# RG-LRU gates of a hybrid trunk: the decay by an exponential in place of a reciprocal

**Profile.** One profiled execution on the slowest core, in us unless ns is written; L12 is line 12 of the kernel. 1 busy time (PEld: TensorE's weight loads), 2 busy tenths in 40 slices (PEclk: granted clock), 3 DMA queues, 4 the chain that ended last, 5 costly groups with the idle time before them and its releaser, 6 DMA issues. The chain is left out here.

```text
span 4736.6 us, 59682 instructions
## 1 busy us (share of the span) xinstructions
PE 3245.1 (69%) x21986; PEld 1908.1 (40%) x21986; DVE 3076.3 (65%) x8034; ACT 1159.3 (24%) x3203; POOL 1425.4 (30%) x1298
## 2 busy tenths in 40 slices
PE   7899984677677764489999764677677664444443
PEld 4455552445455442144455431445455442112111
DVE  2443067885864587687854696976964588685554
ACT  2123012332421222223521222232521222122111
POOL 0000003323233334322332324333333334444442
PEclk8999996778788776589999876778788876556555
DMA  8333328989999999968999978989999999999998
GB/s 323 141 135 110 98 72 339 366 316 355 373 401 412 419 383 371 400 258 320 360 371 366 353 281 356 370 323 411 390 415 409 419 394 364 421 421 405 421 421 342
DMA packets 279855, 1610.78 MB, mean 340 GB/s; under 512 B 56411, under 2 KB 61329, under 8 KB 112525
## 3 DMA queue, kind: packets, MB, share of 16 engines
q0 software_dynamic: 184320, 1342.26, 70.4%
q1 hardware_dynamic: 65808, 255.49, 14.5%
q10 hardware_dynamic: 29436, 9.24, 0.8%
HBM read 1597.63 MB, written 7.91 MB: 339 GB/s over the span
## 5 line engine op out<-in xcount | busy, mean ns | idle before, releaser
L527 POOL DMA_INDIRECT ring<-in_peer_uv,units x1280 | 1422.2, 1111 | 3276.6 <-PE psum L922 2347.8
L1810 DVE SCALAR_TENSOR_TENSOR ring<-ring,hrow 128x1024 f32<-128x1024 f32 x1280 | 1544.9, 1223 | 810.7 <-DMA ring<-in_peer_uv,units 796.9
L922 PE MATMUL psum<-ring,diag 128*32 128x256 f32 x10240 | 938.2, 498 | 1222.5 <-ACT diag L1255 1209.7
L540 PE MATMUL psum<-hT,wslot 128*128 128x384 f32 (+1 forms) x4224 | 1286.4, 462 | 17.6 <-issue 8.0
L922 PEld LDWEIGHTS psum<-ring,diag 128*32 128x32 f32 x10240 | 325.3, 132 | 1752.5 <-ACT diag L1255 1435.5
L540 PEld LDWEIGHTS psum<-hT,wslot 128*128 128x128 f32 x4224 | 848.1, 205 | 448.7 <-issue 108.5
L1296 ACT ACTIVATE gel<-hid 128x2 f32<-128x2 f32 x640 | 129.3, 202 | 1631.4 <-DVE ring L1810 1599.9
L1255 ACT ACTIVATE diag<-pick,wgt 128x32 f32<-128x32 f32 x1280 | 338.7, 312 | 736.5 <-DVE wgt L1818 627.6
L540 PE MATMUL psum<-region,wslot 128*128 128x384 f32 (+1 forms) x1536 | 451.8, 450 | 13.6 <-DVE region L1650 9.2
L540 PEld LDWEIGHTS psum<-region,wslot 128*128 128x128 f32 x1536 | 297.9, 198 | 161.5 <-issue 24.8
L1818 DVE TENSOR_TENSOR wgt<-gel,units 128x2 f32<-128x2 f32 x640 | 100.5, 157 | 160.6 <-ACT gel L1296 150.6
(11 more groups left out here) (250 smaller groups left out, 2933.3 us busy)
## 6 DMA issues: line engine op xcount, KB each, us to landing
wslot<-in_w_tiles SPq DMA_DIRECT2D x360, 512.0 KB
ring<-in_w_modt SPq DMA_DIRECT2D x24, 2048.0 KB, 8.9
ring<-in_peer_uv,units POOLq DMA_INDIRECT x1280
wslot<-in_w_gate SPq DMA_DIRECT2D x32, 128.0 KB
region<-in_states_t SPq DMA_DIRECT2D x16, 256.0 KB
region<-in_states_n SPq DMA_DIRECT2D x16, 256.0 KB
out_new_ssd_sample<-region ACTq DMA_DIRECT2D x16, 256.0 KB
xT<-in_x_t SPq DMA_DIRECT2D x1, 2560.0 KB, 8.9
```

What stands on the lines that cost most here:

```text
L527: pool.indirect_dma_start(ring[:, n, :], None, table, bass.IndirectOffsetOnAxis(ap=units[:, s % 2, block, 0, quad:quad + 1].bitcast(U32), ...
L540: last = pe.matmul(out, wslot[:, n % SLOTS, k * P:(k + 1) * P], src(k), start=k == 0, stop=k == KT - 1)
L922: last = pe.matmul(psum[c * BLOCK:(c + 1) * BLOCK, block % 2, block // 2 * 256:(block // 2 + 1) * 256], diag[:, n, :], ring[:, n, D + c * ...
L1810: dve.scalar_tensor_tensor(out=ring[:, n, 0:D], in0=ring[:, n, 0:D], scalar=1.0, in1=hrow[:, e % 2, :], op0=ALU.mult, op1=ALU.mult, accum_ ...
```

**Timings so far.**

| | before |
|---|---|
| time, median of 3 | 4742.3 us (4737.82 to 4742.53) |
| time of the profiled execution | 4738.38 us |
| its span | 4736.6 us |
| PE busy | 3245.1 us (69%) |
| DVE busy | 3076.3 us (65%) |
| ACT busy | 1159.3 us (24%) |
| POOL busy | 1425.4 us (30%) |
| moved by DMA | 1610.78 MB, mean 340 GB/s |
| L1627 DVE RECIPROCAL | 32 instructions, 68.6 us |

**Computes.**

```python
def rglru(xb, h0, wa, ba, wx, bx, lam):
    ...
    r = jax.nn.sigmoid(jnp.einsum('blnd,nde->blne', xblk, wa)... + ba)
    i = jax.nn.sigmoid(jnp.einsum('blnd,nde->blne', xblk, wx)... + bx)
    log_a = -LRU_C * r * jax.nn.softplus(-lam)          # LRU_C = 8
    a = jnp.exp(log_a)
    u = jnp.sqrt(-jnp.expm1(2.0 * log_a)) * (i * xf)
    h[t] = a[t] * h[t-1] + u[t]                          # lax.scan
    ...

def peer(h, wq, k1, k2, u, v):
    ... # top 16 of 128 x 128 keys for each of 8 heads: expert indices e, gates g
    act = jax.nn.gelu(jnp.einsum('td,tkd->tk', hx, u[ex])) * gx
    return jnp.einsum('tk,tkd->td', act, v[ex])
```

**Patch.** With t = tanh(log_a / 2), the kernel before forms the decay a = (1+t)/(1-t) and the input factor sqrt(-t)/(1-t) with a reciprocal on VectorE. Now t goes to the buffer of the root, and ScalarE computes a = exp(log_a) from the gate tanh in a further activation, with a constant `lam2` made once. Since 1/(1-t) = (1+a)/2, VectorE multiplies by (1+a) and the factor 1/2 sits under the root as 0.25. The reciprocal, the pass that makes 1-t and the pass that makes a are gone from VectorE. The last product on VectorE now waits for the exponential (`lr_e`), and ScalarE waits for its own tanh before it overwrites R.

```diff
@@ setup
         lamH = sb("lamH", [P, DEPTH, KT])
+        lam2 = sb("lam2", [P, DEPTH, KT])
...
-                self.rec = room(26 * N, N)
@@ ScalarE, lru_stage
                         act.wait_ge(S["lr_q"], at("lr_q", r, k))
-                        act.activation(q, q, ACT.Sqrt).then_inc(S["lr_root"], 1)
+                        act.activation(q, q, ACT.Sqrt, scale=0.25).then_inc(S["lr_root"], 1)
                     if 1 <= i < 9:
                         k = i - 1
-                        R, I, Gl = (lay.lru[2 * n + k % 2] for n in (0, 1, 3))
+                        R, I, Q, Gl = (lay.lru[2 * n + k % 2] for n in range(4))
...
                         act.wait_ge(S["gates_read"], at("gates_read", r, 2 * k))
-                        act.activation(R, R, ACT.Tanh, scale=lamH[:, l, k:k + 1], bias=lamH[:, l, k:k + 1]).then_inc(S["lr_t"], 1)
+                        act.activation(Q, R, ACT.Tanh, scale=lamH[:, l, k:k + 1], bias=lamH[:, l, k:k + 1]).then_inc(S["lr_t"], 1)
+                        act.wait_ge(S["lr_t"], at("lr_t", r, k))
+                        act.activation(R, R, ACT.Exp, scale=lam2[:, l, k:k + 1], bias=lam2[:, l, k:k + 1]).then_inc(S["lr_e"], 1)
                         act.activation(Gl, bank(3 + k % 2)[:, 0:lay.N], ACT.Gelu_apprx_tanh).then_inc(S["lr_g"], 1)
@@ VectorE, lru_stage
                         dve.wait_ge(S["lr_t"], at("lr_t", r, k))
-                        st(dve.tensor_scalar(lay.rec, A, -1.0, 1.0, ALU.mult, ALU.add))
-                        dve.tensor_scalar(Q, A, -1.0, 1e-30, ALU.mult, ALU.max).then_inc(S["lr_q"], 1)
-                        settle()
-                        st(dve.reciprocal(lay.rec, lay.rec))
+                        dve.tensor_scalar(Q, Q, -1.0, 1e-30, ALU.mult, ALU.max).then_inc(S["lr_q"], 1)
+                        dve.wait_ge(S["gates_read"], at("gates_read", r, 2 * k + 1))
                         st(dve.scalar_tensor_tensor(X, X, 1.0, lay.lx[:, k, :], ALU.add, ALU.mult))
                         settle()
-                        st(dve.scalar_tensor_tensor(A, A, 1.0, lay.rec, ALU.add, ALU.mult))
-                        st(dve.tensor_tensor(X, X, lay.rec, ALU.mult))
+                        dve.wait_ge(S["lr_e"], at("lr_e", r, k))
+                        st(dve.scalar_tensor_tensor(X, A, 1.0, X, ALU.add, ALU.mult))
@@ VectorE, setup
+                st(dve.tensor_scalar(lam2[:].rearrange("p l k -> p (l k)"), lam, -4.0, None, ALU.mult))
+                settle()
                 dve.tensor_scalar(lam, lam, -2.0, None, ALU.mult).then_inc(U["vectors"], 1)
```

More of the change, by code:

```diff
@@ L171 @@
        "zth": 8, "zg": 8, "zsq": 8, "z_sum": 8, "zmean": 1, "zroot": 1,
-       "gates_read": 16, "lr_t": 8, "lr_g": 8, "lr_q": 8, "lr_root": 8, "lr_fin": 8,
+       "gates_read": 16, "lr_t": 8, "lr_e": 8, "lr_g": 8, "lr_q": 8, "lr_root": 8, "lr_fin": 8,
        "mg": 16, "m1": 8, "m2": 8, "merged": 8, "x_new": 8,
```

**Forecast.** VectorE was taken to pace the gathers in regions 1 to 3 until the DMA does at 421 GB/s, and ScalarE to pace region 0. The terms -24 + 6, about -18 us, gave 4724 us, range 4694 to 4741 us.

**After the run.** Change in run time: -0.42%.

| | before | after |
|---|---|---|
| time, median of 7 | 4742.53 us (4737.82 to 4745.9) | 4722.3 us (4717.11 to 4731.76) |
| time of the profiled execution | 4738.38 us | 4722.3 us |
| its span | 4736.6 us | 4720.6 us |
| DVE busy | 3076.3 us | 2994.4 us |
| ACT busy | 1159.3 us | 1187.9 us |

The ratio is 0.9958, with a 95% interval of 0.9948 to 0.9969: about 20 us faster, which is a quarter of the 82 us that VectorE lost in busy time.

What follows compares the result with a forecast made beforehand.

Steps and rivals of the forecast that it cites:

- The cause: RG-LRU stages of regions 1 to 3: VectorE, busy 77 of 85, 90 of 100 and 92 of 100 us, paces the gathers.
- The sizes on VectorE: Regions 1 to 3: VectorE loses 2.4 us per 256-wide block and about 3.2 us at width 384, 64 us in all.
- ScalarE's cost in region 0: Region 0, where ScalarE sets the pace: eight exponentials of about 0.65 us with their waits lengthen the stage by 6 us.
- The table loads: ScalarE: exponential shares tanh's table; first blocks of regions 1 to 3 may add six loads of 1.3 us, mostly in idle time.
- The step that failed: Regions 1 to 3: DMA paces next; at 421 GB/s windows shrink by 29 us in all, some 80% taken, 24 us.
- The sum: Whole kernel: 24 us gained in regions 1 to 3 and 6 us lost in region 0, about -18 us.
- The rival: Every block pays another 1.3 us table load, region 0 grows 16 us, DMA returns 5 us: 4753 us; slower by over 0.2%: 0.07.

**Why the prediction was right, and which of its steps was not.**

**The cause.** The kernel became 20 us faster because VectorE, busy 95 to 97% of the time, paced the expert gathers in the RG-LRU stages of regions 1 to 3 (the three that run beside gathers), and three of its passes a block went away there. When a reciprocal that nobody reads was put back on VectorE in these regions, last in its step, the kernel took 4738.97 us against 4739.07 us before (ratio 0.9998): the gain was gone. That reciprocal gives back some 48 us of VectorE's time; the little that the stages still saved, 12.4 us between their scans, was balanced by what the change costs in region 0.

**The sizes on VectorE** were nearly right. The forecast was 2.4 us for a 256-wide block and 3.2 us for a 384-wide one. A 256-wide block's opening passes ran 3.14 us before (3402.52 to 3405.66) and 1.00 us after (3396.24 to 3397.24): 2.1 us. The forecast added durations, but neighbouring passes overlap (one reciprocal ran from 3389.27 to 3391.01 us and the next pass began at 3390.93). A 384-wide block lost the 3.2 us (4.5 to 1.4 us, medians of region 2). That makes some 60 us in regions 1 to 3, where 64 were forecast.

**ScalarE's cost in region 0** (the stage ahead of the first gather) had the right sign and mechanism. The forecast was 6 us. ScalarE is full there (51.13 of 52 us busy after), and TensorE waits for its GELUs. Its period for a block, by the square roots at 385.83 and 393.17 us, is 7.34 us; before it was 6.60 us:

```profile
382.11 0.52 ACT L1141 ACTIVATE region<-region 128x384 f32<-128x384 f32 x1
...
388.71 0.52 ACT L1141 ACTIVATE region<-region 128x384 f32<-128x384 f32 x1
```

The difference, 0.74 us, is the exponential with its wait: 5.9 us in eight blocks. The matmuls wait for the delayed GELU (rows of the changed kernel's timeline: start, duration, engine, instruction, idle before it):

```profile
384.57 5.43 PE L540 MATMUL psum<-hT,wslot 128*128 128x384 f32 x16 [0.61 <-ACT region L1157]
385.83 0.52 ACT L1141 ACTIVATE region<-region 128x384 f32<-128x384 f32 x1
386.38 1.28 ACT L1151 ACT_TABLE_LOAD   x1
387.67 0.58 ACT L1151 ACTIVATE region<-psum,vec 128x384 f32<-128x384 f32 x1
...
391.91 5.43 PE L540 MATMUL psum<-region,wslot 128*128 128x384 f32 x16 [1.91 <-ACT region L1157]
393.17 0.52 ACT L1141 ACTIVATE region<-region 128x384 f32<-128x384 f32 x1
```

In the changed kernel's profile the first gather is issued 3.8 us later than before, but its region 0 also began 1.4 us earlier (the first of the eight tanhs that make t starts at 337.3 us against 338.7). With the exponential in region 0 alone the kernel took 4754.4 us against 4739.07, ratio 1.0024 (1.001 to 1.0039), so 5 to 18 us. The first gather is issued 7.4 us later in that run: about 5.9 us of ScalarE's and 1.7 us from a granted clock of 0.72 behind the stage, after TensorE's wait of 1.91 us. The forecast had no term for the clock. Whether 6 us was too small for the whole kernel is not settled, as the interval begins at 5, and what else lies in the 5 to 18 us is not resolved.

**The table loads** came as forecast: exponential and tanh share a table. In the first block of regions 1 to 3, where tanh needed no load, one load for the exponential and one for the GELU were added: 3 and 3. The Trainium skill ("ScalarE: Activation LUTs", section "Table sets: the hidden batching unit") lists tanh in the set of exp, and the trace agrees: the 29 loads ahead of the tanhs remained 29, and the exponential loaded only 3 times of 32.

**The step that failed is why only a part of VectorE's 60 us returns.** The forecast said that the DMA takes over: by the bytes of the three stages at 421 GB/s they could give back at most 29 us, of which 24 were taken. The stages gave back 39 us between their scans, 14.5, 14.2 and 10.0. One reason is that a stage's bytes are not fixed: a gather that no longer falls in a shorter stage falls behind it (the stage of region 2 moved 364 GB/s x 68 us = 24.8 MB before and 416 GB/s x 54 us = 22.5 MB after). And regions 1 and 2 are held by something else. With gathers of half the bytes the changed kernel's stage takes 79 us in region 1, as with whole ones, and 57 us in region 2 against 54. The limits are:

- Region 1: eight blocks have seven intervals between scans, and 7 x 2.1 = 15 us of VectorE's passes went away; 14.5 came back. VectorE still paces it (74.44 of 79 us).
- Region 2: ScalarE and TensorE, both nearly full (51.46 and 50.80 of 54 us); 7 x 3.2 = 22 us of passes went away and 14.2 came back. Within the stage ScalarE waits for others only 1.8 us, and TensorE's 3 us of idle time are waits for ScalarE (rows below). What the gathers gain goes by TensorE. Before, it was idle for 68 - 56.9 = 11.1 us of the stage; afterwards for 3.2 us, and it is busy for all of the 31 us behind it. The gathers were issued 7.0 us ahead of before at the 481st and 17.6 us at the 521st, a gain of 10.6 us across the stage. With halved gathers TensorE was idle for 68 - 62.55 = 5.5 us before the change, and the gathers gained 5.8 us. No run relieved one of the two engines alone, so which of them would hold the stage by itself is not shown.
- Region 3: here the DMA has a share. The stage shrinks by 10.0 us with whole gathers and by 12.4 us with halved ones; 7 x 2.1 = 15 us of passes went away.

```profile
ACT gel L1298 <- DVE ring L1810: 1.8, 1, 1.8
PE psum L922 <- ACT diag L1257: 3.0, 3, 1.7
```

These are all the waits of ScalarE and TensorE in region 2 of the changed kernel (us in total, times, longest).

**The sum** came out near in part by luck, since errors of the terms cancel. By the ratios, the exponential in regions 1 and 2 alone is worth about 20 us (0.9958, 0.9944 to 0.9971), in region 3 alone 11 us (0.9977, 0.9968 to 0.9987), and in region 0 alone it costs 11 us (1.0024): 31 - 11 = 20 us, the measured change, where 24 - 6 was forecast. The intervals are wide enough to move each term by 4 to 7 us. The changed kernel's own profile adds up otherwise: its gathers start 3.8 us late and gain 19.9 us. Across region 3 their lead grows from 15.3 us (761st gather) to 21.8 (841st), but it is 17.5 at the 1041st and 16.2 at the last. Behind region 3 VectorE waits for gathers for 102.7 us of 279, where it waited 94.6 of 274 before, at 410 and 411 GB/s. So in the full change the DMA may take back most of region 3's gain, although a change in region 3 alone keeps it. With one profile of each, this is not settled.

**The rival** that would have ended slower, a table load in every block, did not occur. If the DMA alone had kept the gain down, the change would have been worth 45 to 60 us with halved gathers; it was worth 28.8 us by the medians (4140.77 us and 4111.97 us). Four runs of each leave 16 to 46 us, so here it is the unchanged 79 us of region 1 and the 57 us of region 2 that speak against the DMA, more than the total.

**What to carry to other kernels.**

Where several stages run the same code with different neighbours, move work from one engine to another stage by stage: here the exponential pays where VectorE paces the gathers (the stages of regions 1 to 3) and costs where ScalarE is full and no gather runs (region 0). A DMA rate near its highest does not show that the DMA is the limit: region 1 ran at 411 GB/s and was no shorter with half the bytes. Before crediting one engine's saved time, look at the idle time of each other engine in that stage: in region 2 the gathers gained 10.6 us, close to TensorE's 11 us of idle time and well short of the 22 us of passes that VectorE saved between the scans.

**What the runs showed of the hardware.**

- A change of ScalarE's table set costs 1.3 us here: the load at 386.38 us begins 0.03 us after the square root's end at 386.35, lasts 1.28 us, and the tanh begins at 387.67. The Trainium skill ("ScalarE: Activation LUTs", section "What ACT_TABLE_LOAD costs") gives 1283 ns for the load, and the trace agrees; it adds a drain that makes a switch about 2.66 us, and no such 2.66 us lies between the square root's end and the tanh here, so the measurement decides.
- A wait of 1.91 us on TensorE, behind shorter ones of at most 0.62 us, was followed by a fall of the granted clock in three of the four profiles that have the exponential in region 0. With the exponential in region 0 alone it was 0.50 (1.2 GHz) from 395 to 398 us and 0.76 as a mean of 393 to 400 us; the other two (a dead reciprocal put into the other regions, and gathers of half the bytes) also show 0.76 over 7 us. In the changed kernel's profile it stayed at 1.00 (2.4 GHz). The sixteen matmuls took 7.12 us in the three and 5.43 us in the one. In the four profiles with the reciprocal in region 0 TensorE waited 0.8 us there, and the sixteen took 5.43 us.
- VectorE's reciprocal takes 1.74 us for 128x256 and 2.55 us for 128x384 float32 elements, where a pass over two operands takes 0.42 and 0.56 us (the kernel before).
